# A hybrid decoder layer on eight cores: output projection moved into the mixer's block, DRAM scratch relaid, places of all instruction streams redrawn

**Profile.** The page is one execution under the profiler, slowest core; times in us unless marked ns, Lnnn a source line. Parts: engine busy times, 40 slices in busy tenths (PEclk is TensorE's granted clock), DMA queues, the critical chain, the costliest instruction groups (busy, mean ns, idle before and its releaser), DMA issues. The chain is left out here.

```text
span 1050.2 us, 16614 instructions; the slowest of 8 cores (1031.1 to 1050.2 us)
## 1 busy us (share of the span) xinstructions
PE 870.5 (83%) x6762; PEld 731.4 (70%) x6762; DVE 540.2 (51%) x1090; ACT 392.8 (37%) x611; POOL 236.5 (23%) x153
## 2 busy tenths in 40 slices
PE   2799999999599963658769889899683969999996
PEld 2677787878488853546547766677672769999996
DVE  3555056505727501558938849958442484443332
ACT  5455434344225420134234423434221464333322
POOL 4314020203014420122001131110011051444431
PEclk9999999999799985869879979899885879999998
DMA  7322221212123329955164362240403955554411
GB/s 218 124 81 68 81 81 61 81 60 80 61 86 110 97 84 166 188 148 107 58 113 100 71 130 67 53 83 17 76 25 95 336 210 218 185 181 181 182 61 41
DMA packets 104635, 117.15 MB, mean 112 GB/s; under 512 B 56560, under 2 KB 88176, under 8 KB 100080
## 3 DMA queue, kind: packets, MB, share of 16 engines
q1 hardware_dynamic: 101536, 103.64, 36.5%
q10 hardware_dynamic: 3024, 12.45, 3.1%
HBM read 95.14 MB, written 20.94 MB: 111 GB/s over the span
## 5 line engine op out<-in xcount | busy, mean ns | idle before, releaser
L72 PE MATMUL proj_acc<-layer_h_hi,proj_w_hi 128*128 128x512 f32 (+2 forms) x456 | 172.6, 379 | 1.2 <-POOL proj_w_lo L300 1.2
L73 PE MATMUL proj_acc<-layer_h_lo,proj_w_hi 128*128 128x512 f32 (+2 forms) x456 | 167.4, 367 | 0.0
L74 PE MATMUL proj_acc<-layer_h_hi,proj_w_lo 128*128 128x512 f32 (+2 forms) x456 | 167.3, 367 | 0.0
L300 POOL TENSOR_TENSOR proj_w_lo<-proj_w_raw,proj_w_hi 128x1024 fp32r<-128x1024 f32 x25 | 73.8, 2953 | 232.5 <-ACT proj_w_hi L318 232.4
L72 PE MATMUL out_bank<-out_h_hi,out_gu_hi 128*128 128x256 f32 x352 | 100.4, 285 | 3.7 <-POOL out_gu_lo L2172 3.7
L73 PE MATMUL out_bank<-out_h_lo,out_gu_hi 128*128 128x256 f32 x352 | 100.4, 285 | 0.0
L74 PE MATMUL out_bank<-out_h_hi,out_gu_lo 128*128 128x256 f32 x352 | 100.3, 285 | 0.0
L2167 POOL TENSOR_TENSOR out_w_lo<-out_w_raw,out_w_hi 128x1024 fp32r<-128x1024 f32 x22 | 73.9, 3361 | 110.9 <-ACT out_w_hi L2243 110.9
L72 PEld LDWEIGHTS proj_acc<-layer_h_hi,proj_w_hi 128*128 128x128 f32 x456 | 86.6, 190 | 16.3 <-POOL proj_w_lo L300 1.7
L73 PEld LDWEIGHTS proj_acc<-layer_h_lo,proj_w_hi 128*128 128x128 f32 x456 | 86.6, 190 | 14.8 <-issue 1.7
L74 PEld LDWEIGHTS proj_acc<-layer_h_hi,proj_w_lo 128*128 128x128 f32 x456 | 86.5, 190 | 13.8
(11 more groups left out here) (299 smaller groups left out, 1695.4 us busy)
## 6 DMA issues: line engine op xcount, KB each, us to landing
out_gu_raw<-in_w_gate_up SPq DMA_DIRECT2D x22, 1024.0 KB, 6.1
proj_w_raw<-in_w_in SPq DMA_DIRECT2D x26, 512.0 KB, 4.1
out_w_raw<-in_w_down SPq DMA_DIRECT2D x22, 512.0 KB, 3.6
turn_xt<-in_x SPq DMA_DIRECT2D x16, 512.0 KB, 6.6
proj<-proj_work ACTq DMA_DIRECT2D x6, 1024.0 KB, 3.9
form_kv<-proj SPq DMA_DIRECT2D x16, 384.0 KB, 5.1
form_bc<-rows SPq DMA_DIRECT2D x32, 192.0 KB, 5.2
proj<-proj_row ACTq DMA_DIRECT2D x4, 1024.0 KB, 4.0
```

Source lines behind the costliest of these rows:

```text
L72: pe.matmul(out, w_hi, a_hi, start=start, stop=False)
L73: pe.matmul(out, w_hi, a_lo, start=False, stop=False)
L74: return pe.matmul(out, w_lo, a_hi, start=False, stop=stop)
L300: pool.tensor_tensor(w_lo[:, r % SPLIT, :], w_raw[:, r % RAW, :], w_hi[:, r % SPLIT, :].bitcast(F32), ALU.subtract).then_inc(lo_done, 1)
```

**Old kernel.**

| | us |
|---|---|
| median of 3 runs (1054.67 to 1084.3) | 1055.06 |
| the profiled execution's own time | 1052.19 |
| its span on the slowest core, core 2 | 1050.2 |
| other cores' spans | 1031.1 to 1049.0 |
| PE busy | 870.5 |
| DVE / ACT / POOL busy | 540.2 / 392.8 / 236.5 |

**Computes.**

```
h   = rms_norm(x, w0);            proj = h @ w_in
o_dn  = gated_deltanet(...)       # 6 heads of 64: chunked triangular solve, then a scan over chunks
o_cf  = conformer_conv(...)       # 256 channels, 31 taps, layer norm, silu
o_nsa = nsa_mixer(...)            # 6 heads: compressed + selected-block + window attention
mix = concat([o_dn, o_cf, o_nsa]) @ w_out
x = x + rms_norm(mix, w1)
h = rms_norm(x, w2)
x = x + rms_norm((silu(h @ w_gate) * (h @ w_up)) @ w_down, w3)
```

**Modification.**

- **Projection.** The squares of a long strip are summed after pieces 1 and 2 of the later strip, not 0 and 1. `conformer(1)` stands on DVE at strip 13, behind the first query strip's convolution. The conformer's mean, variance, root and output each move by one to two strips later. Keys and values of DeltaNet are stored to a new scratch `dkv`, laid out so that a tile is one run of 3072 bytes in each partition (the store is then in runs of 512 bytes). The compressed branch's strips are stored so that `pairs` loads runs of 4096 bytes.
- **Solve.** X and its transpose are stored as they lie (two DMAs, runs of 4096 bytes, instead of eight with runs of 128 bytes) and read back by eight DMAs with runs of 128 bytes (before: one with runs of 768 bytes and four with runs of 128).
- **Output projection.** A new stream `OutProject` in the mixer's block, over four accumulator banks, three of them from the ring. NSA and DeltaNet write `m_hi` and `m_lo` in SBUF themselves; only the conformer's part goes through DRAM. Strips 3 to 7 of `w_out` are multiplied in the weave, strips 0 to 2 after each own tile's DeltaNet output. ACT makes `w_hi` and POOL makes `w_lo` (DVE did before). The buffers for the weights (`late`) are those of `DeltaForm` and `DeltaSolve`, so their loads wait until form 15 is stored and the last solve is sent. The feed-forward block then starts with the squares.
- **Places.** All yields and starts are new numbers; starts are lists.

```diff
@@ project_in
-            between = {2: softplus, 5: decays, 16: cf_squares, 18: cf_root, 19: cf_out}
+            between = {2: softplus, 5: decays, 18: cf_squares, 20: cf_root, 21: cf_out}
...
-                if tile < T_NQ and tile % 2:
-                    conformer(tile // 2)
+                if tile == T_CF + 1:
+                    conformer(0)
                 if r in root_row:
                     normalise(root_row[r])
+                if r == 13:
+                    conformer(1)
...
-                    if tile in LONG and c < 2:
-                        sum_squares(tile, slice(2 * c, 2 * c + 2))
+                    if tile in LONG and 1 <= c < 3:
+                        sum_squares(tile, slice(2 * c - 2, 2 * c))
@@ DeltaForm.sync, Compress.sync
-        sp.dma_start(self.kv[...], sh.proj[T_DK:T_DK + 6, :, tok].rearrange("m p t -> p m t"))
+        sp.dma_start(self.kv[...], sh.dkv[:, t, :, :])
...
-                by_step = self.proj[t][at, :].rearrange("d (l r n) -> d r l n", r=2, n=P)
+                by_step = self.proj[t][at, :].rearrange("d (r l n) -> d r l n", r=2, n=P)
@@ DeltaSolve.sync
             sp.wait_ge(who.sem, who.after(what, g))
-            for b in range(self.BLOCKS):
-                dst = sh.x_dram[k, b * n:(b + 1) * n, group, :].rearrange("i t (h c) -> (t h) i c", h=DN_HEADS)
-                sp.dma_start(dst, src[b * per:(b + 1) * per, :, :]).then_inc(self.sent, 16)
+            sp.dma_start(sh.x_dram[k, g], src).then_inc(self.sent, 16)
...
-        sp.dma_start(sh.x_pack[...], sh.x_dram[0, :, group, :])
         for b in range(self.BLOCKS):
...
+            sp.dma_start(sh.x_pack[at, g % 2, :, :, :], x)
+            sp.dma_start(sh.xt_pack[at, g % 2, :, :, b % 2 * n:(b % 2 + 1) * n], xt)
@@ OutProject (new; orders of the engines)
+    def sync(self, sp, x):
+        yield 2.62
+        for t in (NT - 2, NT - 1):
+            self.form.is_stored(sp, t)
+        sp.wait_ge(self.form.v.sem, self.form.v.after("qkB", NT - 1))
+        sp.wait_ge(self.solve.sent, NT // DN_GROUP * 2 * 16)
+        sp.dma_start(self.cf, self.mixed).then_inc(self.cf_in, 16)
+        for i, k in enumerate(self.ORDER):
+            if i >= self.SLOTS:
+                yield 2.27 + 8.02 * i
+                sp.wait_ge(self.w_lo_d, i - self.SLOTS + 1)
+            sp.dma_start(self.w_raw[:, i % self.SLOTS, :], self.prm["w_out"][k * P:(k + 1) * P, :]).then_inc(...)
...
+    def scalar(self, act):
...
+            if i < self.SLOTS:
+                act.wait_ge(nsa.pe.sem, nsa.pe.after(f"s{6 - self.SLOTS + i}t{TB - 1}", last))
+            else:
+                act.wait_ge(self.w_used, i - self.SLOTS + 1)
+            act.activation(self.w_hi[:, i % self.SLOTS, :], self.w_raw[:, i % self.SLOTS, :], ACT.Copy).then_inc(self.w_hi_d, 1)
+    def gpsimd(self, pool):
...
+            yield 15.3 + 5.13 * i
+            at = slice(None), i % self.SLOTS, slice(None)
+            pool.wait_ge(self.w_hi_d, i + 1)
+            pool.tensor_tensor(self.w_lo[at], self.w_raw[at], self.w_hi[at].bitcast(F32), ALU.subtract).then_inc(self.w_lo_d, 1)
+    def tensor(self, pe, ends):
+        nsa, carry, early = self.nsa, self.carry, KT - 3
+        for i in range(early):
+            yield 24.9 + 4.31 * i
+            pe.wait_ge(self.w_lo_d, i + 1)
...
+            for n in range(OWN_TILES):
+                done = self.products(pe, i, n)
+            done.then_inc(self.w_used, 1)
+        for n in range(OWN_TILES):
+            yield ends[n]
+            pe.wait_ge(carry.ends_v.sem, carry.ends_v.after("lo", NT - OWN_TILES + n))
+            for i in range(early, KT):
+                pe.wait_ge(self.w_lo_d, i + 1)
+                done = self.products(pe, i, n)
+            done.then_inc(self.summed, 1)
@@ mix_tokens
-        PACE, FORM_UNIT, APPLY_UNIT, CARRY_UNIT, NSA_AT, NSA_TO = 15, 1.26, 1.49, 0.994, 42.7, 290
...
+        FORM_UNIT, APPLY_UNIT, CARRY_UNIT = 1.27, 1.53, 1.03
+        FORM_AT = [4.375, 15.6, 38.6, 51.43, 67.6, 78.06, 89.4, 104.9, 132.9, 145.9, 163.9, 174, 193.9, 209, 218.9, 234.2]
+        SOLVE_AT = [66.7, 129.5, 188.4, 249.6]
+        APPLY_AT = [122, 137, 147, 161.4, 183.9, 196.9, 207.9, 221.8, 241.9, 257, 266.8, 281, 302.8, 315.8, 330.5, 352]
+        CARRY_AT = [138, 152.3, 169, 180.9, 199.4, 210.8, 235, 247, 258, 274.5, 292, 303.4, 321.1, 335.9, 351, 386.6]
+        NSA_AT, NSA_SPAN = [43.47, 168.9], [119.6, 133.9]
+        OUT_AT, OUT_UNIT = 307, 1.05
+        ENDS = [159.4, 154]
@@ NSA and DeltaCarry outputs (vector; ACT writes m_hi just before)
+        dve.tensor_tensor(self.m_lo[own], self.bank.of("ot", t)[...], self.m_hi[own].bitcast(F32), ALU.subtract)
+        yield 40.1
+        dve.wait_ge(self.a.sem, self.a.after("hi", t))
+        dve.tensor_tensor(sh.m_lo[self.own(t)], self.z[:, :, :], sh.m_hi[self.own(t)].bitcast(F32), ALU.subtract)
```

More of the change, by code:

```diff
@@ L968, in __init__, with keep @@
         self.banks, self.count, self.reader = banks, 0, [None] * len(banks)
+    def keep(self, pe, size):
+        for who, what, when in filter(None, self.reader[size:]):
+            pe.wait_ge(who.sem, who.after(what, when))
+        self.banks, self.count = self.banks[0:size], 0
 class Banks:
@@ L1271, in sync @@
     def sync(self, sp, t):
-        yield -14.8
+        yield -5.45
         if t >= 2:
@@ L2282, in _ @@
                 split_gu(j)
-            for r in range(KT, KT + AHEAD):
-                split_wide(r)
+            for j in range(AHEAD):
+                split_wide(j)
             for j in range(FT):
```

513 lines of the change are left out of this document (258 added, 255 removed).

**After the run.** The edit saved 3.9% of the run time.

The changed kernel takes 0.961 of the time before (95% interval 0.955 to 0.966): its four runs are 1011.6 to 1089.5 us around a median of 1021.9, against 1055.8 us for the kernel before on the same chip. The profiled execution took 1016.2 us, its slowest core, now core 7, 1014.4. The forecast was 1004 us: faster it is, by 36 us between the profiled executions and by 41 by the ratio, where 51 were expected.

A forecast was written before the change was run, and what follows sets the result against it. PE, busy 83% of the span, was taken as the only engine near its limit. Terms of -16, -8, -13, -25, +7 and +4 sum to -51: 1001 us for the profiled execution, 1004 us for the median; range 984 to 1032.

The forecast's parts named there:

- rival A: Mixer's body swallows its gains: fixed orders wait longer, as DVE and ACT release them; 1025 us, chance 0.22.
- Term 2: Mixer's start: `pairs` loads of long runs issue faster, so the first keys' load goes earlier; minus 8 us (0 to minus 17).
- Term 3: Solve's round trip of X: new places fill PE's waits for `xt_pack` with other work; minus 13 us (0 to minus 24).
- Term 6: Mixer's body: every stream's place is new and a fixed order can wait anywhere; plus 4 us (minus 10 to plus 15).
- term 5: Mixer's tail: five output projection strips interleaved between the carries of tiles 12 to 14; plus 7 us (plus 3 to plus 30).
- Term 1: Projection: conformer's move and later sums save PE's waits, less 2 us of lost cover; minus 16 us (minus 18 to minus 9).
- The far end's second saving: Mixer's start, far end: the other four `pairs` loads, on which NSA's start hangs, shrink by about as much; 9 us more.
- I take two thirds: Solve's round trip: share of PE's 19.4 us of `xt_pack` waits taken to come out as time won, giving minus 13.
- Term 4: Output projection, last transposes to first square: 10.8 us instead of 35.6; minus 25 us (minus 22 to minus 27).
- I take 7 off: Mixer's tail: denser work should hold PE's full clock, where much of the old 46.1 us was half clock; 7 us off.
- Rival B: Tail's join: POOL paces it and the kernel is slower, five strips costing 59 us instead of 7; 1083 us, chance 0.07.
- the signs that I named: Checks on projection's end, first `form_kv` issue, PE's `xt_pack` waits (below 6 us), join (10 to 12) and tail (50 to 56).

The follow-up runs named there:

- e2: The changed kernel with conformer(1) back at strip 11, ahead of the first query strip's convolution; ratio to the kernel before 0.969.
- e5: The changed kernel with keys, values and compressed strips stored and loaded in the short runs of before, places as changed; ratio to the kernel before 0.961.
- e4: The kernel before with only the changed kernel's places (yields and start lists of the mixer's streams); ratio to the kernel before 0.997.
- e1: The changed kernel with the feed-forward's norm weight `w_pre` loaded in the mixer's tail, into a free weight slot; ratio to the kernel before 0.955.
- e7: The changed kernel with 45 of the 60 products of the five interleaved output projection strips left out; ratio to the kernel before 0.955.
- e8: The changed kernel with the join's eight `w_lo` on VectorE instead of GpSimd, at the same places; ratio to the kernel before 0.962.

**Why the prediction was right, and where it was too big.**

The direction, the range and the place of the largest terms were right. Of the 51 us forecast, 35.8 came between the slowest cores. The missing 15 are 5.0 at the mixer's start, 6.0 in the tail, 3.7 at the feed-forward's head, for which I had no term, and small change; in the mean of the cores the body is 4.5 us short as well. By the ratio the time is 1014 us, about halfway between the forecast (1004) and rival A (1025): of the 17 us that terms 2, 3 and 6 promised together, 7.6 came. The terms that missed all missed towards too much gain, so the direction owes nothing to luck; only within term 5 did 3 us charged for GpSimd, which never appeared, hide part of the miss.

**Term 1, projection: right in sum (-16, measured -15.4 and -14.0), with its parts shown.** The conformer's place gives 14.2, which e2 shows as wait and half clock; the sums give 3.3 where I took 3.8; the lost cover was taken at 2 and is about 3.5, of which 2.5 us are seen as longer waits for `w_lo` (1.2 before, 3.7 now).

**Term 2, the mixer's start: -8 forecast, -3.1 measured, and for another reason.** The step that failed is the inference from issue time to start: I read that four `pairs` loads take SP 8.0 us and that short runs keep the queues busy. The issue did shrink to 2.7 (4.3 with the short runs of e5), but what PE waits for is the crowd of transfers at a DMA share of about 1. e5 brings the short runs back and the start stays; e4 has short runs and shows the whole 3.4 us. So the 3 us come with the new places, the order of the loads, and not with the layout. The far end's second saving was not seen either: in the changed kernel the second four `pairs` loads still take SP 6.2 us. The Trainium skill (DMA: Bandwidth & Descriptors, Specifications), which puts line rate at 512 bytes and above, was the better guide: by that rule the layout gains nothing, and e5 agrees (0.961 with and without); I had weighed two rates of unlike stretches against it, and that weighing was the mistake.

**Term 3, the round trip: the waits went, the time did not.** Its length was forecast at 13.9 us:

```profile
710.82 2.81 SPq L1212 DMA_DIRECT2D x<-layer_late  x2
716.30 0.32 SPq L1220 DMA_DIRECT2D dn_x_pack<-x  x1
...
721.10 0.52 SPq L1221 DMA_DIRECT2D dn_xt_pack<-x  x1
```

From the first store (710.8) to the last read's issue (721.1) are 10.3 us, and 3.0 to its landing: 13.3. The place, too, hid it as worked out (17.3 us of waits to under 1 in e4). The step that failed is the last one, "I take two thirds". In the changed kernel PE's idle time in the body fell by 15.0 us (62.5 to 47.5 in the mean), even more than the 13; but its busy time rose by 10.5 (275.7 to 286.2) for almost the same work. (In the other kernels with this body, idle time is 44.9 to 51.6 and busy time 282.7 to 286.6, so both figures stand within a few us.) The clock explains all of it. The mean over the whole stretch, 0.885 to 0.868, hides this, since it counts the clock of idle time too. Weighted by the clock granted while PE was busy, the work is 247.5 us at full clock before and 247.6 after, and the mean clock of PE's busy time fell from 0.898 to 0.865. Why it fell, no run here shows. With terms 3 and 6 together -9 was forecast and -4.5 measured.

Rival A, as written, had DVE or ACT releasing new waits of PE. In the mean of the cores PE's waits in the body for transfers fell from 22.4 us to 4.8, those for DVE rose from 26.1 to 30.5, those for ACT fell from 10.5 to 8.4. So a little of A is there (and DVE's own wait for the `D` blocks grew, 2.6 to 10.6), but the larger part went into slower matmuls, which I had not among the rivals at all.

**Term 4, output projection: right in size.** -25 forecast, -25.3 measured; 9.7 us from the last `ot` to the first square on core 7, with 10.8 forecast. But the term stopped at the first square. It priced what the 24 us of PE work had cost and not what they had covered: the landing of `w_pre`, and the distance between `hn` and `gu_lo`. On the slowest core that is 3.8 us (19.0 to 15.2), shown by e1.

**Term 5, the tail: +7 forecast, +12.1 measured, the worst miss.** The products are what was said: weighted by the clock as above, PE's work in the tail rose by 14.4 us at full clock (25.6 to 40.0), where 13.5 were forecast. The step that failed is "I take 7 off" for a full clock: half clock had cost 11.2 us of busy time before (36.8 less 25.6) and costs 8.2 now (48.2 less 40.0), so 3.0 came back. The forecast's 2.5 us of idle time did not fill either: it rose by 0.8. The clock of core 7's tail, piece by piece:

```profile
729.50:738.00 8.50, 8.35 (x149) 7.30 (x147) 2.65 (x9) 3.31 (x8) 1.80 (x3) 0.62 0.46 156
...
744.50:751.40 6.90, 6.90 (x66) 5.24 (x60) 1.23 (x4) 2.36 (x4) 6.90 (x4) 1.00 0.66 198
...
760.00:775.00 15.00, 10.45 (x184) 8.74 (x183) 5.39 (x15) 4.14 (x8) 3.91 (x6) 0.95 0.03 13
775.00:782.00 7.00, 5.90 (x74) 5.12 (x74) 3.35 (x9) 0.90 (x2) 5.36 (x4) 0.50 0.01 2
782.00:788.60 6.60, 3.54 (x38) 3.17 (x35) 2.60 (x7) 0.51 (x2) 1.65 (x2) 0.50 0.10 30
```

It starts low, as it did before, is full from 742.8 to 773.6, round the five strips (744.5 to 763.9), and ends on the half clock. e7 shows the other side: without most of the strips' products the clock is lower still (0.73), and a product costs under half its length. POOL's `w_lo` was taken at 3.6 from the feed-forward and took 2.4 here, near the estimate of 2.5 that the factor of two of the Trainium skill (GPSIMD Engine Reference, Key points) had given; I had charged 3 us for it, and no wait of that kind appears. Rival B, POOL as the pace, is out: with `w_lo` on DVE (e8) the tail gets longer.

**Term 6, orders: +4 forecast,** not separable from term 3; e4 shows what places alone do in the old kernel: +2.3 in the tail, and +2.3 in the body, which is within its variation.

Of the signs that I named, three came as said: the projection ended at 373 with no wait at the old L685, PE waited 0.0 to 2.6 us for `xt_pack`, and the join took 10.1 in the mean of the cores (9.7 on core 7, where 10 to 12 was said). The first keys' load, forecast within 8 us of the mixer's first, came 8.8 after it (5.8 after the first load of the compressed branch, where the earlier trace rows begins). And the tail took 59.1 us instead of 50 to 56.

**What to carry to other kernels.**

When a long piece of work moves away, list the transfers that are issued beside it: they were covered by it, and the first of them that someone needs is on the path afterwards. A wait of a transfer that is hidden by moving work in front of it is not time won until one sees what that work ran into; PE's busy time at a lower clock counts as much as a wait, so compare idle time, busy time and the clock granted in busy time, over all cores, before and after. And a layout of longer runs is worth testing alone before it is paid for: here it was worth nothing, while one helper's place by two strips was worth 14 us.

**What the hardware showed that I had not expected.**

A VectorE instruction with two SBUF inputs stood still for as long as GpSimd ran one that it met: `hn` 4.99 us instead of 0.75 beside a `gu_lo` of 4.53 on core 7, and so on three more cores. The Trainium skill (SBUF — State Buffer, SBUF: two separate sides) has the rule: the port pair that the two engines share is an exclusive lock, held for the whole instruction, and it counts VectorE operations with two SBUF inputs among those that need it when the GpSimd operation reads SBUF. The trace agrees: on each of the four cores the long `hn` ends 0.55 or 0.56 us after `gu_lo` does. The rule also fits 30 conformer taps of 0.48 us that took 19.6 us after the change and 15.6 before: in the former stretch GpSimd ran two `w_lo` and two taps lasted 2.5 us, each beside one of them; in the latter GpSimd ran nothing.

The length of GpSimd's `w_lo` depends on its company too, and the same rule fits: it is 2.38 us in the median in the mixer's tail and 3.33 in the mean in the feed-forward. There 16 of 22 last 3.57; each begins while VectorE is at work on `gu_lo`, which goes on for 1.31 us more, and 3.57 less 1.31 is 2.26.

And eight cores that run one program on data of one shape differ by 11 to 17 us in a body of some 335. A single core's profile shows a mechanism well, but is a poor measure of a few microseconds.
